# Two layers and a second block on one core: the gate and up products of each feed-forward as seven half-size products

**Profile.** The page is one execution under the profiler, slowest core; times in us unless marked ns, Lnnn a source line. Parts: engine busy times, 40 slices in busy tenths (PEclk is TensorE's granted clock), DMA queues, the critical chain, the costliest instruction groups (busy, mean ns, idle before and its releaser), DMA issues.

```text
span 3318.2 us, 40330 instructions
## 1 busy us (share of the span) xinstructions
PE 3261.9 (98%) x16417; PEld 2646.5 (80%) x16417; DVE 1223.7 (37%) x2060; ACT 1229.1 (37%) x1830; POOL 1382.5 (42%) x614
## 2 busy tenths in 40 slices
PE   8999999999999999999999999999999999999998
PEld 6888877788888888877788887778866796878887
DVE  4220476432203220386432205743455434542211
ACT  4322445432314222445443314521366452343322
POOL 5444532354445444532354445553211242434442
PEclk9999999999999999999999999999999999999999
DMA  5332321233323332321233323238233432223332
GB/s 141 98 95 97 89 72 56 71 96 96 96 101 95 95 96 101 84 77 52 74 92 97 99 95 102 77 86 186 78 86 91 135 83 58 91 87 89 102 102 70
DMA packets 470469, 305.99 MB, mean 92 GB/s; under 512 B 68840, under 2 KB 441944, under 8 KB 470284
## 3 DMA queue, kind: packets, MB, share of 16 engines
q1 hardware_dynamic: 469464, 303.36, 31.8%
q10 hardware_dynamic: 820, 0.04, 0.0%
HBM read 296.72 MB, written 6.64 MB: 91 GB/s over the span
## 4 chain that ended last, share of the span: by engine, by line
PE 86%; DVE 9%; ACT 2%; DVEq 1%; issue 1%; DMA 0%; SPq 0%; POOL 0%; ACTq 0%
PE ps L545 37%; PE ps L563 13%; PE ps L3175 5%; PE ps L959 3%; PE ps L2852 3%; PE ps L1303 3%; PE ps L2497 3%; PE ps L1531 2%; PE ps L1311 2%; DVE h_lo L392 1%; PE ps L3153 1%; PE ps L798 1%; PE ps L2176 1%; PE ps L2864 1%; PE ps L2896 1%; PE ps L2874 1%
## 5 line engine op out<-in xcount | busy, mean ns | idle before, releaser
L179 POOL TENSOR_TENSOR w_lo<-w_raw,w_hi 128x1024 fp32r<-128x1024 f32 x518 | 1279.2, 2472 | 1891.1 <-ACT w_hi L171 1890.3
L171 ACT ACTIVATE w_hi<-w_raw 128x1024 fp32r<-128x1024 f32 x518 | 543.8, 1054 | 1001.7 <-PE ps L545 354.6
L545 PE MATMUL ps<-h_hi,w_hi 128*128 128x512 f32 x1952 | 768.1, 393 | 7.0 <-DVE h_lo L392 4.3
L545 PE MATMUL ps<-h_hi,w_lo 128*128 128x512 f32 x1952 | 760.4, 390 | 0.0
L545 PE MATMUL ps<-h_lo,w_hi 128*128 128x512 f32 x1952 | 760.3, 390 | 0.0
L545 PEld LDWEIGHTS ps<-h_hi,w_hi 128*128 128x128 f32 x1952 | 366.8, 188 | 89.9 <-issue 7.0
L545 PEld LDWEIGHTS ps<-h_lo,w_hi 128*128 128x128 f32 x1952 | 366.9, 188 | 78.2 <-issue 3.4
L545 PEld LDWEIGHTS ps<-h_hi,w_lo 128*128 128x128 f32 x1952 | 366.9, 188 | 77.1
L563 PE MATMUL ps<-a_hi,w_hi 128*128 128x512 f32 x640 | 249.0, 389 | 0.0
L563 PE MATMUL ps<-a_lo,w_hi 128*128 128x512 f32 x640 | 249.0, 389 | 0.0
L563 PE MATMUL ps<-a_hi,w_lo 128*128 128x512 f32 x640 | 249.0, 389 | 0.0
(11 more groups left out here) (499 smaller groups left out, 5235.5 us busy)
## 6 DMA issues: line engine op xcount, KB each, us to landing
w_raw<-in_w_in_dram SPq DMA_DIRECT2D x128, 512.0 KB, 3.8
w_raw<-in_ffn_w_gate_dram SPq DMA_DIRECT2D x88, 512.0 KB, 3.8
w_raw<-in_ffn_w_up_dram SPq DMA_DIRECT2D x88, 512.0 KB, 3.8
w_raw<-in_ffn_w_down_dram SPq DMA_DIRECT2D x88, 512.0 KB, 3.4
w_raw<-in_w_ffn_in_dram SPq DMA_DIRECT2D x44, 512.0 KB, 3.7
w_raw<-in_w_out_dram SPq DMA_DIRECT2D x24, 512.0 KB, 3.5
w_raw<-in_w_ffn_out_dram SPq DMA_DIRECT2D x22, 512.0 KB, 3.5
w_raw<-in_w_branch_dram SPq DMA_DIRECT2D x16, 512.0 KB, 3.5
```

The costliest lines, as they stand in the source:

```text
L171: act.activation(self.hi[:, s, :, :], self.raw[:, s, :, :], ACT.Copy).then_inc(self.halved[s], 1)
L179: pool.tensor_tensor(self.lo[:, s, :, :], self.raw[:, s, :, :], self.hi[:, s, :, :].bitcast(F32), ALU.subtract)\
L545: mm = pe.matmul(out, w, (c.h_hi, c.h_lo)[low][:, k, :], start=(k == 0 and i == 0), stop=(k == KD - 1 and i == 2))
```

**Old kernel.**

| | us |
|---|---|
| median of 3 runs (3318.94 to 3319.91) | 3319.2 |
| span of the profiled execution | 3318.2 |
| PE busy | 3261.9 (98%) |
| POOL busy | 1382.5 (42%) |
| ACT busy | 1229.1 (37%) |
| DVE busy | 1223.7 (37%) |

**Task.**

```python
def swiglu_ffn(x, w_gate, w_up, w_down):
    return (jax.nn.silu(x @ w_gate) * (x @ w_up)) @ w_down
# in the layers:
x = x + 0.5 * swiglu_ffn(rms_norm(x, ffn1_norm_w[l]), ffn1_w_gate[l], ffn1_w_up[l], ffn1_w_down[l])
...
x = x + 0.5 * swiglu_ffn(rms_norm(x, ffn2_norm_w[l]), ffn2_w_gate[l], ffn2_w_up[l], ffn2_w_down[l])
# at the end of the second block, on the normed x:
gt, up = jnp.split(h @ w_ffn_in, 2, axis=-1)
x = x + rms_norm_2((jax.nn.silu(gt) * up) @ w_ffn_out, norm_g[3])
```

**Modification.** In each feed-forward the first two gate/up pairs (`WHOLE` = 2) are made as before. The other 20 pairs go by Strassen's scheme in Winograd's form. A pair is a 2 x 2 block product: the two halves of the features (chunks 0 to 3 and 4 to 7) are the inner blocks, gate and up are the two column blocks, tokens 0 to 255 (`EARLY`) and 256 to 511 (`LATE`) are the two row blocks. Eight half products become seven, each of 4 chunks x 3 = 12 matmuls on 256 tokens; in exchange four sums of weight halves are made for each pair, three sums of `h` (and their difference that replaces half of `h_hi` and `h_lo`) once for each feed-forward, and the seven products are combined by adds out of PSUM.

- On ACT, eight scaled copies make plain `h` at the start (L902), then the high parts of the three sums; for each pair the high parts of four weight sums and of the second half of the up tile, a copy of three half tiles into PSUM banks 0 to 2 (`set_aside`; DVE reads one operand of each weight sum there, except for the first pair, whose sums read SBUF alone), a copy of the first product (`keep`), and a Silu that writes into PSUM bank 3 (`spare`).
- On DVE, four sums of `h` and three low parts at the start; for each pair four weight sums, seven adds and scalings of 256 tokens, one scaling and one multiplication of 512. `m.a` keeps the plain activation.
- On POOL, for each pair the gate tile's low part as before, and five low parts of half tiles (`pair_low`) in place of the up tile's.
- On PE the order of a pair is sixth, fifth, second, seventh, third, the next pair's first, fourth.
- `a_hi` and `a_lo` are made in the down product, in a ring of six rows (`row_high` on ACT, `row_low` on DVE); the first six from the end of the gate/up stage.
- SP's load of a tile waits also until the sums have read the tile that lies in the slot (`read_too`).
- In the fifth feed-forward the turns stand four behind each of the two whole pairs, over three banks; turn 3 waits for `keep` 0, and the last wait is for all eight.

The diff, cut to this:

```diff
+        @c.on.tensor
+            def product(out, w_hi, w_lo, x_hi, x_lo, opens):
+                for k in range(KH):
+                    for i, (wt, x) in enumerate(((w_hi, x_hi), (w_hi, x_lo), (w_lo, x_hi))):
+                        mm = pe.matmul(out, wt[:, k, :], x(k), ...)
...
+            def sixth(n):
+                pe.wait_ge(c.pair_low.sem, qb + 4 * n + 1)
...
+            for i in range(WHOLE):
+                whole(i)
+                if turns is not None:
+                    for k in range(4 * i, 4 * i + 4):
+                        turns[0](pe, k)
+            if turns is not None:
+                turns[2](pe)
+            first(0)
+            for n in range(N):
+                if n == 0:
+                    pe.wait_ge(c.mix_low.sem, nb + 3)
+                sixth(n)
+                if n == 0:
+                    pe.wait_ge(c.mix_low.sem, nb + 4)
+                fifth(n)
+                second(n)
+                seventh(n)
+                third(n)
+                if n < N - 1:
+                    first(n + 1)
+                fourth_product(n)
...
+        @c.on.scalar
+            w.high_to(act, t0 + 2)
+            act.wait_ge(c.x_done.sem, c.x_done.n)
+            for k in range(KD):
+                ins = act.activation(m.h[:, k, :], c.x_T[:, k, :], ACT.Copy, scale=c.gains[:, own, k:k + 1])
+            ins.then_inc(c.h_scaled.sem, 1)
+            w.high_to(act, t0 + 3)
+            root_on(act)
+            for i, made in ((0, 2), (2, 3), (1, 4)):
+                mix_high(i, made)
+            silu(0, (c.gate_out.sem, gb + 1))
+            w.high_to(act, gate_tile(0))
+            w.wait_used(act, t0 + 1)
+            if turns is not None:
+                for k in range(4):
+                    turns[1](act, k)
+            pair_high(0)
+            seventh_high(0)
+            silu(1, (c.gate_out.sem, gb + 2))
+            w.high_to(act, gate_tile(1))
...
+            act.activation(c.h_hi[:, 0:KH, LATE], m.sum[:, :, :], ACT.Copy).then_inc(c.mix_high.sem, 1)
+            keep(0)
...
+        @c.on.gpsimd
+            w.low_to(pool, gate_tile(0))
+            pair_low(0)
+            w.low_to(pool, gate_tile(1))
+            for n in range(N - 1):
+                pair_low(n + 1)
+                w.low_to(pool, gate_tile(n + 2))
...
+            for n in range(N):
+                p = (WHOLE + n) % 2
+                if n:
+                    second_gate(n - 1)
+                if n < N - 1:
+                    pair_first(n + 1)
...
+            for j in range(4):
+                row_low(j)
+            second_gate(N - 1)
+            multiply(KF - 1)
...
@@ turn_x
-        if k >= 4:
-            pe.wait_ge(c.kept.sem, kb + k - 3)
+        if k >= 3:
+            pe.wait_ge(c.kept.sem, kb + k - 2)
+        if k == 0:
+            pe.wait_ge(c.h_scaled.sem, c.h_scaled.n + 1)
```

More of the change, by code:

```diff
@@ L562, in _ @@
                 for i, (wt, low) in enumerate(w.passes(t0 + j, m)):
-                    mm = pe.matmul(c.ps[:, m, :], wt, (hi, lo)[low][:, j, :], start=(j == 0 and i == 0), stop=False)
+                    mm = pe.matmul(c.ps[:, m, :], wt, (hi, lo)[low][:, j % A_RING, :], start=(j == 0 and i == 0), stop=False)
             w.used_by(mm, t0 + j)
@@ L638, in ffn, with pairs_read @@
+def pairs_read(c, t0):
+    for n in range(KF - WHOLE):
+        t = t0 + 2 * (WHOLE + n)
+        c.w.read_too[t] = c.pair_made.at(4 * n + 3)
+        c.w.read_too[t + 1] = c.pair_made.at(4 * n + 4)
+def ffn(nc, c, acc, scale, own, g, finish=None, turns=None, late_sum=False):
     w = c.w
     a = c.arena
+    ps = c.ps
     t0 = w.take(3 * KF)
+    N = KF - WHOLE
     with a.scope():
-        a_hi, a_lo = a.sb("a_hi", [P, KF, SEQ], F32R), a.sb("a_lo", [P, KF, SEQ], F32R)
-        both = a.sb("both", [P, 4, SEQ])
@@ new lines, in bank, with raw, high, low @@
+        def bank(n, x):
+            return ps[:, (4, 5 + 2 * (n % 2), 6)[x], 0:HALF]
+        def raw(t, half):
+            return w.raw[:, t % SLOTS, KH * half:KH * half + KH, :]
+        def high(t, half):
+            return w.hi[:, t % SLOTS, KH * half:KH * half + KH, :]
+        def low(t, half):
+            return w.lo[:, t % SLOTS, KH * half:KH * half + KH, :]
+        def first_sum(n):
+            return w.lo_plain[:, up_tile(n) % SLOTS, 0:KH, :]
+        def fourth(n):
+            return 2 + n % 2
```

407 lines of the change are left out of this document (327 added, 80 removed).

**Predicted.** The prediction took PE to bound the kernel: span 3318.2 - 83 for pairs + 4 x (12 + 2.7) for starts and ends + 21.6 for the fifth + 12 for the clock = 3327.6, so 3329 us, range 3292 to 3358.

**Effect.** The edit hardly moved the run time (+0.17%).

The changed kernel takes 3324.4 us, the median of 20 runs (3319.1 to 3329.3), against 3319.0 for the kernel before (3314.9 to 3323.7). The ratio is 1.0017, with a 95% interval of 1.0010 to 1.0024: 5.4 us longer, a difference that the interval holds apart from zero but that lies inside the 0.2% that I had called too small to tell from no change. The prediction was 3329. The scheme saves what it should in the pairs, and all of that and a little more goes back, most of it in twenty waits. The executions spread with the mean clock that TensorE was granted: the six of 0.982 and 0.983 took 3326.5 to 3329.3 us, of the nine of 0.985 and more eight stayed under 3324.4.

A forecast was written before the change was run, and what follows sets the result against it.

The forecast's parts named there:

- What bounds, and the pairs: Mid-stage, only PE's work counts; a pair falls from 10.88 to 10.05 us, 83 us over 100 pairs.
- Rival (c): Pairs don't hold 10.05 us because POOL sets the pace: 20 us more, 3349; chance 0.12.
- rival (d): Weight loads of 0.19 us set the pace of 256-column products: 512 us more than before, 3831; chance 0.02.
- the estimate: From the skill's page, 98 ns per 256-column matmul, called halfway by columns; the scheme would lose 194 us over 100 pairs.
- The others keep up: Inside a pair of 10.05 us, POOL is busy 8.4 to 9.6 us, ACT some 6.9, DVE some 7.0.
- The tightest hand-over: Inside a pair, DVE passes the add for the third product by about 4.3 us; that product starts at 5.7.
- The start: At a stage's start PE waits 3.4, 2.2 and 5.3 us, with hand-overs 12; ends 6 and 16.
- The end: Ahead of the down product PE waits for the first row's low part, 0.6 to 2.9 us, taken as 2.7.
- The fifth: Fifth feed-forward loses 3.9 at the first turn, 14.0 at turn 3, 1 and 2.7: 21.6 us, ends 18 to 24.
- The clock: After waits PE runs at granted clock 0.50; 12 us lost in all, ends 5 to 17.
- rival (b): Gain and losses cancel within 7 us: start 10, end 2, fifth 21, clock 10, giving 3315; chance 0.24.
- Rival (a): POOL and DVE miss each other, so a start costs 6, an end 0.6, giving 3289; chance 0.26.

The follow-up runs named there:

- product issued twice: Changed kernel with the first product of each pair from the second on issued twice into the same bank: 3457.2 us, against 3324.4.
- the move at the end: Changed kernel with the low parts of the first four down-product rows made inside the last pair on VectorE: 3311.5 us, against 3324.4.
- those at the start: Two separate edits of the changed kernel: ScalarE's gate-tile copy earlier, 3321.0 us; the new half of h ahead of the second Silu, 3324.1 us.
- the gate tile ahead: Changed kernel with ScalarE's copy of the first pair's gate tile moved behind the first high copy of activation sums: 3321.0 us, against 3324.4.
- filled waits: Changed kernel plus 20, 12 and 24 useless matmuls ahead of the first, sixth and fifth product of each stage: 3326.9 us, against 3324.4.
- only four were filled: Changed kernel plus the same useless matmuls at stage starts, but none in the fifth feed-forward: 3320.2 us, against 3324.4.
- all moves: Changed kernel with both start weight tiles, gate tile, half of h, row low parts and keeps all moved earlier: 3283.5 us, 0.9894 of the kernel before.

**Where the prediction was right and where not.**

**What bounds, and the pairs.** Right. A pair is 10.08 us where I had 10.05 (0.1200 a matmul against 0.1196 in the earlier trace rows), so 80 us instead of 83. The product issued twice shows that it is PE's time alone. Rival (c) (POOL's pace) and rival (d) (weight loads) don't occur. One slip has no weight: 256 columns are a third of the way from 128 to 512 and not half; the estimate was worked out by the third, and no term of the sum uses it.

**The others keep up.** Right, with room: DVE 6.57 (I had 7.0), ACT 6.33 (6.9), POOL 8.71 (8.4 to 9.6). The tightest hand-over was named right: it is the one that breaks when the sums come from SBUF.

**The start.** Right in mechanism and in the order of releasers, too large in size. For the third feed-forward I had 3.4, 2.2 and 5.3 and added 1.1 for hand-overs; measured 3.03, 2.26 and 3.48. The step that failed is the third: I let the second Silu begin 0.8 us too late and gave the last low part a whole wait behind POOL, where it was held for 0.27 (L1051, 1.49 us). The hand-overs needed no addition. It is the other way round in the first feed-forward, which I took like the others: there 7.63, 1.01 and 2.26. Two rows show why, the wait and the scaled copies:

```profile
51.76 0.58 PE L781 MATMUL ps<-h_hi,w_hi 128*128 128x256 f32 x1 [7.63 <-POOL w_lo L184]
...
29.84 5.00 ACT L902 ACTIVATE h_plain<-x_T,gains 128x512 f32<-128x512 f32 x8
```

The copies start 13.2 us behind PE's first matmul of the stage (16.63), in the third feed-forward 4.9 (1033.02 against 1028.13), since ACT makes the squares there beside the whole pairs. I had read one start and multiplied.

**The end.** Right: 2.39 against 2.7, with the row and the POOL tile that were named.

**The fifth.** Right in its places, too large: 2.69, 12.64, 0.75 and 2.39 are 18.5 against 21.6. The step that failed is the first. I had put a weight tile between the squares and the scaled copies; it is made ahead of the squares, so that the copies start at 2952.54, 0.9 earlier than I had them (counted from the stage's start, which is 1.1 earlier itself), and the chain behind them ends earlier by that and another 0.4. The order of ACT that I had listed under the change has no tile between the squares and the copies; I took the row from the kernel before.

**The clock.** Near in size, but the term lacked a part. I had 12 us; the rest of the table and the one slow down product are 17.2, the upper end of what I gave it. The clock is 11.4 of that, 9.7 in steps at half clock in the first four stages and 1.7 in the down product. What the waits cost beyond their brackets, 3.4 in the first four, I had not counted at all; the 2.4 of the fifth I haven't split.

**The sum.** My terms gave +9.4 for the span, it was +3.8. The waits were 15.8 too large (80.4 against 64.6), the rest 5.2 too small, the pairs' gain 3 too large; 2 us lie between the stages. The forecast was 4.6 us too high, less than its errors, which partly cancelled; that much of its nearness is luck. The outcome is by its size that of rival (b), near no change, to which I had given 0.24, but with other terms: of a start of 10 and a clock of 10 the one was smaller and the other larger. Rival (a), that POOL and DVE miss each other, is false: they meet at the second sum (2.90 us at 1039.71 instead of 1.23), at the first weight sum and at the first row, as forecast. Its rule, faster once all losses stay well below the gain, was borne out by moving ten instructions.

**What to carry to other kernels.**

A scheme that saves on the bounding engine pays in full only in the steady state; price its start, its end and every stage that differs, each from its own rows, before multiplying. After such a change look first at queue order on the engines that now feed the bound: here the same instructions in another order were worth 41 us, half of what the scheme itself saves. A wait that goes is a gain only if nothing stands right behind it: the move at the end paid nearly in full alone, those at the start only in part until they were made together.

**What the runs showed of the hardware that I had not expected.**

The same wait of PE, 2.39 us at the end of a stage, is followed by a granted clock of 0.50 at the down product in some stages and not in others: in the changed kernel in the second, with the gate tile ahead in the second to fourth, with filled waits in the third and fourth, when only four were filled in the second and third, and with one product twice in none. Over the eight kernels that have this wait in all five stages it is 13 of 40. It costs 1.4 to 1.6 us each time against the down product that follows the same wait at full clock (108.69, in the fifth 119.57). What decides it the runs don't show.

At half clock a matmul of 256 columns follows the last after 0.213 us, at full clock after 0.120: 1.78 times, not 2. So half clock costs such a product less than half of its pace.

A VectorE reciprocal, with one input, took its 3.35 us unchanged beside a whole POOL tile (with all moves 1025.63 to 1028.98, beside 1026.52 to 1028.91); so the gate tile can stand there without holding up the reciprocal or the sums around it.
